# Partial sums of the down weights: two runs at five-unit spacing with whole transfers, instead of even spacing with half transfers

### Which function is being tuned?

```python
n1 = rmsnorm(x, norm_mix_g);  proj = n1 @ w_in            # x: 256 rows x 2048
mix = concat(mlstm(...), rglru(...));  x = x + mix @ w_out
n2 = rmsnorm(x, norm_ffn_g)
gate, up = split(n2 @ w_up)                               # w_up: 2048 x 11264
gate = causal_dwconv(gate, ffn_conv_w, ffn_conv_b)        # three taps
x = x + (silu(gate) * up) @ w_down                        # w_down: 5632 x 2048
y = rmsnorm(x, norm_final_g)
```

### What was edited?

It replaces the even spacing by a fixed one and writes both programs as a loop over two runs of nine iterations (72 units each). Within a run the 14 sums belong to units 1, 6, 11, ... 66; the last three iterations (24 units) carry none. A sum's load is one transfer of 1 MB, and its store is one of 1 MB. Both are issued *ahead* of a unit's load, not behind it: ahead of the load of unit u in SUMS_AT stand, in this order, the store of the sum before (SUMS_GAP = 5 units earlier) and the load of this one. The store waits for the whole sum. DVE does the first part of a sum right after the split of unit u and the second after the split of unit u + 1. The wait of the first part for earlier stores is left out for the first sum of a run, and DVE waits at the end of each run for all stores of it.

```diff
-UP_UNITS = 2 * RING * (UP_ITERS - 1)
-SUMS_AT = [1 + (UP_UNITS - 9) * t // (2 * PAIRS - 1) for t in range(2 * PAIRS)]
-SUMS_STORE = 6
+RUN_UNITS = 2 * RUN_ITERS * RING
+SUMS_AT = tuple(range(1, 71, 5))
+SUMS_GAP = 5
...
-            def load_group(group, view, col, behind=None):
+            def load_group(group, view, col, ahead=None):
                 for s in range(RING):
+                    if ahead:
+                        ahead(s)
                     load(group, s, view[s, :, :, bass.ds(col, COLS)],
                          raw[:, s, :].rearrange("p (c n) -> p c n", c=CH))
-                    if behind:
-                        behind(s)
...
-            def load_for_sums(t, row):
-
-                run, q = divmod(t, 2 * RUN_PAIRS)
+            def load_for_sums(run, q):
+
                 half, i = divmod(q, RUN_PAIRS)
-                k = run * RUN_TILES + (RING + 2 * i) + row
-                if t:
-                    sp.wait_ge(t_summed, T_SUMS * (t - 1) + (T_SUMS if row else 1))
-                sp.dma_start(s_raw[:, row * HALF:(row + 1) * HALF], down_rows[k, :, half * HALF:(half + 1) * HALF]).then_inc(t_raw_landed, 16)
-
-            def store_sums(t, part):
-
-                sp.wait_ge(t_summed, T_SUMS * t + (T_SUMS if part else 1))
-                sp.dma_start(sums_dram[t, :, part * HALF:(part + 1) * HALF], s_raw[:, (2 + part) * HALF:(3 + part) * HALF]).then_inc(t_stored, 16)
+                src = down_rows[bass.ds(run * RUN_TILES + (RING + 2 * i), 2), :, half * HALF:(half + 1) * HALF]
+                sp.dma_start(s_raw[:, 0:2 * HALF].rearrange("p (k n) -> p k n", k=2), src.rearrange("k p n -> p k n")).then_inc(t_raw_landed, 16)
+
+            def store_sums(run, q):
+
+                t = run * len(SUMS_AT) + q
+                dst = sums_dram[bass.ds(t, 1)].rearrange("t p n -> p (t n)")
+                sp.wait_ge(t_summed, t * T_SUMS + T_SUMS)
+                sp.dma_start(dst, s_raw[:, 2 * HALF:4 * HALF]).then_inc(t_stored, 16)
...
-            for j in range(1, UP_ITERS):
+            with sp.Fori(0, RUNS) as run:
+                for it in range(RUN_ITERS):
+                    for g in range(2):
+
+                        def sums_of(s, unit=(2 * it + g) * RING):
+                            if unit + s - SUMS_GAP in SUMS_AT:
+                                store_sums(run, SUMS_AT.index(unit + s - SUMS_GAP))
+                            if unit + s in SUMS_AT:
+                                load_for_sums(run, SUMS_AT.index(unit + s))
+
+                        load_up(run * RUN_ITERS + (it + 1), g, sums_of)
+            for j in range(RUNS * RUN_ITERS + 1, UP_ITERS):
                 for g in range(2):
-
-                    def sums_of(s, unit=(2 * (j - 1) + g) * RING):
-                        here = unit + s
-                        for part in range(2):
-                            if here + 1 - part in SUMS_AT:
-                                load_for_sums(SUMS_AT.index(here + 1 - part), part)
-                            if here - SUMS_STORE - part in SUMS_AT:
-                                store_sums(SUMS_AT.index(here - SUMS_STORE - part), part)
-
-                    load_up(j, g, sums_of)
+                    load_up(j, g)
             load_body(G_DOWN, w_down, 0, 0)
-            sp.wait_ge(t_stored, 32 * 2 * PAIRS)
+            sp.wait_ge(t_stored, 16 * 2 * PAIRS)
...
-            def weight_sums(t, first):
-
+            def weight_sums(run, q, first):
+
+                t = run * len(SUMS_AT) + q
                 if first:
-                    dve.wait_ge(t_raw_landed, 32 * t + 32)
-                    if t:
-                        dve.wait_ge(t_stored, 32 * t)
+                    dve.wait_ge(t_raw_landed, t * 16 + 16)
+                    if q:
+                        dve.wait_ge(t_stored, t * 16)
...
-            for j in range(UP_ITERS - 1):
...
-                        for part in range(2):
-                            if here - 1 - part in SUMS_AT:
-                                weight_sums(SUMS_AT.index(here - 1 - part), part == 0)
...
+            with dve.Fori(0, RUNS) as run:
+                for it in range(RUN_ITERS):
+
+                    def split_and_sum(n, group, unit=2 * it * RING):
+                        for s in range(RING):
+                            split_units(group, [s])
+                            here = unit + n * RING + s
+                            if here in SUMS_AT:
+                                weight_sums(run, SUMS_AT.index(here), True)
+                            if here - 1 in SUMS_AT:
+                                weight_sums(run, SUMS_AT.index(here - 1), False)
...
+                dve.wait_ge(t_stored, run * (16 * len(SUMS_AT)) + 16 * len(SUMS_AT))
+            for j in range(RUNS * RUN_ITERS, UP_ITERS - 1):
+                up(j, ACT_SLOTS + 2 * (j - UP_ITERS), lambda n, group: split_units(group))
```

More of the change, by code:

```diff
@@ L458, in _, with load_up @@
                     load_body(b + (G_OUT + half * OUT_BODIES), w_out, b * RING, half)
-            def load_up(j, g, behind=None):
-                load_group(j * 2 + (G_UP + g), up_v, j * COLS + g * D_FF, behind)
+            def load_up(j, g, ahead=None):
+                load_group(j * 2 + (G_UP + g), up_v, j * COLS + g * D_FF, ahead)
             for g in range(2):
@@ L1311, in up @@
                 gate_post(j * 2 + (n_up + 2), j + 1)
-            for j in range(UP_ITERS - 1):
[L1315 to L1318, removed]
-                        for part in range(2):
-                            if here - 1 - part in SUMS_AT:
-                                weight_sums(SUMS_AT.index(here - 1 - part), part == 0)
[L1323 to L1327, removed]
+            with dve.Fori(0, RUNS) as run:
[8 more added lines that the diff above has]
+                                weight_sums(run, SUMS_AT.index(here - 1), False)
+                    j, pair_n = run * RUN_ITERS + it, it - RING // 2
                     up(j, run * RUN_SLOTS + (2 * it if pair_n < 0 else RING + PAIR_SLOTS * pair_n), split_and_sum)
```

### What did one profiled run look like?

One profiled execution on the slowest core, in us unless ns is written; L12 is line 12 of the kernel. 1 busy time (PEld: TensorE's weight loads), 2 busy tenths in 40 slices (PEclk: granted clock), 3 DMA queues, 4 the chain that ended last, 5 costly groups with the idle time before them and its releaser, 6 DMA issues.

```text
span 1147.2 us, 16318 instructions
## 1 busy us (share of the span) xinstructions
PE 1116.9 (97%) x5938; PEld 957.2 (83%) x5938; DVE 876.6 (76%) x1144; ACT 623.4 (54%) x794; POOL 50.9 (4%) x44
## 2 busy tenths in 40 slices
PE   8999999999999999999999999999999999999897
PEld 8888888888888887888888888787887888888785
DVE  6677585775857677887778777887777798989896
ACT  7655474564847543444335343443434487857883
POOL 0100000000000000000000000000000000000002
PEclk9999999999999999999999999999999999999999
DMA  8766657566456588989989998889888899879983
GB/s 253 228 170 202 170 147 223 152 197 176 162 187 205 163 274 274 306 277 326 316 268 294 307 317 298 291 277 313 302 272 302 283 310 337 313 262 308 350 321 117
DMA packets 186727, 293.94 MB, mean 256 GB/s; under 512 B 9228, under 2 KB 151824, under 8 KB 182976
## 3 DMA queue, kind: packets, MB, share of 16 engines
q1 hardware_dynamic: 185664, 291.15, 77.8%
q0 software_dynamic: 448, 1.78, 0.5%
q10 hardware_dynamic: 576, 0.53, 0.1%
HBM read 261.96 MB, written 31.46 MB: 256 GB/s over the span
## 4 chain that ended last, share of the span: by engine, by line
PE 58%; DVE 20%; DMA 14%; ACT 4%; issue 2%; SPq 1%; ACTq 0%; DVEq 0%
PE ps L1430 24%; PE ps L1565 13%; PE ps L1432 12%; DVE w L838 7%; DMA raw<-w_up_dram 7%; PE ps L1614 3%; ACT w L510 3%; DVE fc L1261 2%; PE ps L1427 2%; DMA raw<-sums 2%; DVE w L1172 2%; DMA sums<-s_raw 2%; DVE s_w L1172 2%; DVE s_raw L1294 1%; PE ps L1428 1%
## 5 line engine op out<-in xcount | busy, mean ns | idle before, releaser
L1430 PE MATMUL ps<-xT,w 128*128 128x512 f32 x2048 | 729.6, 400 | 15.8 <-DVE w L838 15.8
L1432 PE MATMUL ps<-xT,w 128*128 128x256 f32 x2048 | 576.9, 282 | 0.0
L510 ACT ACTIVATE w<-raw 128x1024 fp32r<-128x1024 f32 (+3 forms) x377 | 392.1, 1058 | 337.8 <-PE ps L1432 162.2
L838 DVE TENSOR_TENSOR w<-raw,w 128x1024 fp32r<-128x1024 f32 x332 | 406.3, 1239 | 202.4 <-ACT w L510 202.0
L1430 PEld LDWEIGHTS ps<-xT,w 128*128 128x128 f32 x2048 | 387.9, 189 | 111.0 <-DVE w L838 19.1
L1432 PEld LDWEIGHTS ps<-xT,w 128*128 128x128 f32 x2048 | 390.3, 191 | 0.3
L1565 PE MATMUL ps<-w,aT 128*128 128x512 f32 x768 | 176.4, 390 | 2.8 <-DVE aT L844 2.8
L1565 PEld LDWEIGHTS ps<-w,aT 128*128 128x128 f32 x768 | 143.5, 188 | 33.9 <-DVE w L838 3.5
L1614 PE MATMUL ps<-s_w,s_act 128*128 128x512 f32 x336 | 79.9, 393 | 1.6 <-DVE s_act L1172 1.6
L1614 PEld LDWEIGHTS ps<-s_w,s_act 128*128 128x128 f32 x336 | 62.8, 188 | 16.4 <-DVE s_act L1172 2.9
L510 ACT ACTIVATE fs<-fc 128x512 f32<-128x512 f32 x22 | 13.9, 633 | 113.6 <-DVE fc L1261 113.6
(11 more groups left out here) (178 smaller groups left out, 645.9 us busy)
## 6 DMA issues: line engine op xcount, KB each, us to landing
raw<-w_up_dram SPq DMA_DIRECT2D x176, 512.0 KB, 6.6
raw<-w_in_dram SPq DMA_DIRECT2D x92, 512.0 KB, 3.9
s_raw<-w_down_dram SPq DMA_DIRECT2D x72, 512.0 KB, 6.6
sums<-s_raw SPq DMA_DIRECT2D x56, 512.0 KB, 7.6
raw<-w_down_dram SPq DMA_DIRECT2D x44, 512.0 KB, 6.1
raw<-w_out_dram SPq DMA_DIRECT2D x32, 512.0 KB, 4.2
s_raw<-sums SPq DMA_DIRECT2D x16, 1024.0 KB, 7.2
raw<-sums SPq DMA_DIRECT2D x12, 1024.0 KB, 7.1
```

The lines of the kernel that those rows point to most:

```text
L510: return sc.activation(out_, in_, fn, **kw)
L838: v.tensor_tensor(w[:, s, :, 1, :], raw[:, s, :].rearrange("p (c n) -> p c n", c=CH), w[:, s, :, 0, :], ALU.subtract).then_inc(lo_ready, 1)
L1430: mm(full, w[:, s, c, 0, cut], xT[:, kt, :, :].rearrange("p a n -> p (a n)"), start=kt == 0, stop=False)
L1432: ins = mm(rest, w[:, s, c, 1, cut], xT[:, kt, 0, :], start=False, stop=kt == KT - 1)
```

### What were the times without the change?

| | us |
|---|---|
| median of three runs | 1152.9 |
| lowest and highest | 1148.99 and 1154.28 |
| the profiled execution | 1148.99 |
| its span, first to last instruction | 1147.2 |
| mean granted TensorE clock, as a share of full speed | 0.991 |

### What was predicted before the run?

PE, 97% busy, was taken as the bound, with transfers second in the up stage. Stalls of 67.4 us in place of 30.1 add 37.3 to 1149.0, giving 1186.3; 3.9 to the median makes 1190 us, range 1148 to 1235.

### What happened to the run time?

Run time went up by 6.0%.

The changed kernel takes 1219.2 us in the median (1217.8 to 1225.6, 4 runs) against 1150.95 (1148.9 to 1154.3, 4 runs): the ratio is 1.060, 95% interval 1.055 to 1.065. It is 68 us slower, where 37 were forecast. The range of 1148 to 1235 holds it, by being wide; the likeliest case's own range of 1177 to 1195 doesn't.

What follows compares the result with a forecast made beforehand.

Steps and rivals of the forecast that it cites:

- the likeliest case: Up stage: store-to-landing time of 9.2 to 9.9 us behind a burst gives 1177 to 1195 us in all.
- a chain with a period above PE's time: Up stage: each burst waits on the last; 15.8 us per five units against PE's 13.9.
- the gate work's part: Last unit of an iteration: `gate_post` and silu between two splits add 5.6 us to the period.
- nothing moved: Rival, up stage: the bursts are absorbed, 1148 to 1158 us; chance 0.13.
- large transfers won: Rival, up stage: store and load pass side by side, 12.1 us faster, 1141; chance 0.12.
- the queue was the bound: Rival, up stage: at 261 GB/s the queue itself limits, 84 us slower, 1237; chance 0.15.
- X: Burst in the up stage: time from the store's issue to the landing of unit u + 5, taken as 9.7 us.
- The loops: Up stage programs: loops in place of written-out programs cost nothing, as DVE's registers and branches lie in its waits for ACT.
- The count of places: Up stage: eight periods meet every place of an iteration once, 22.0 us of stall; 26/8 of that is 71.5.
- 4.1 us of slack: Up stage: lead of 2.0 us used up once a run, taken off 71.5 to give 67.4 us.
- Nothing for the clock: Up stage: no loss added for PE's lower clock after stalls, since the next stall is shorter by as much.
- SP held up by the sums while the queue is not: Up stage: sign against the forecast, SP held up by the sums long before the queue is.

Runs made afterwards that it cites:

- the written-out kernel: The changed kernel with both programs of the up stage written out instead of looped over two runs: 1209.9 us, ratio 1.050.

### Why was the prediction right, and where it was not?

**The mechanism** was right in the main: the burst directly ahead of every fifth unit load closes a chain with a period above PE's time. It stands in the chain of waits with a store every 16.9 us. Moving the store out of the burst gave back 19 to 25 us, and giving PE six units for the same burst brought the time down to 1169.0. Its sign, its place and the gate work's part (6.0 us for 5.6) were as forecast, and the three rivals by which nothing moved, large transfers won, or the queue was the bound fell. DMA is at 7 to 8 tenths, and equal transfers at equal rate differ by 34 us. How much of the loss is the burst's bytes and how much the wait for the whole sum ahead of it stays open: no run took that wait out of the changed kernel.

**The size** was off: the stage lost 565.5 - 467.0 = 98.5 us, where the sum had 67.4. The steps:

- *X*, taken as 9.7, is 10.8 us. I took the rate of a full queue for the whole burst and counted only the bytes ahead. It moves at 266 GB/s from 473 to 477 us and at 338 only after, and three more unit loads share the queue. The 261 GB/s of the earlier trace rows came after 4 us with little under way (71 and 11 GB/s from 411 to 415 us), too; I read them as the upper bound of X and not as part of each burst. Eight periods take 141.2 us for 133.3; 26/8 x 7.9 = 25.7 us. Some 0.3 us of X are SP's issuing in the looped form.
- *The loops*, costed at nothing. I named DVE's waits as their cover, but the jump back comes behind the last unit of an iteration, where nothing covers: 5.5 us. The profile names no cause for the stand. What fits is the Trainium skill (Runtime: NRT & Kernel Launch, Instruction fetch mechanics): a taken branch to a target outside of the small window held on chip makes the engine wait for code to be fetched. The queue that the profile names q14, instruction, carries 0.26 MB for 0.15 MB in the written-out kernel, which agrees, but no row ties the wait to it.
- *The count of places.* 67.4 + 25.7 + 5.5 = 98.6 against 98.5 is closer than the sum deserves. It took 3.25 gate works and 3.25 `up_post`s for the 26 bursts, but they meet 2 (unit 31 of each run) and 4 (units 11 and 51). At 15.8 us a period that is 427.2 - 361.7 = 65.5 us of stall and not 71.5, and the 4.1 us of slack taken off happen to make up for most of it. By the stores' times, the 26 gaps lose 452.6 - 361.7 = 90.9 us, the gap across the jump 25.8 - 19.5 = 6.3, and what lies outside of them 1.3.
- *Nothing for the clock* fits these gaps, although 21 us more of full-speed work are lost at the lower level: PE's slow work after a stall lies inside the period.
- *The rule to batch transfers* to at least 1 MiB (the Trainium skill, DMA: Bandwidth & Descriptors, Bandwidth) brought nothing measurable here: with halves in the same places 1225.1, with whole ones 1219.2.
- *SP's wait for the whole sum* was in the sum as 1.25 us of the period. It deserved a part of its own: alone, in the kernel before, it costs 34 us. One sign named against the forecast, SP held up by the sums while the queue is not, did come in part: the queue runs empty for 1 us in each of the two waits in the slices above.

Of the signs named, the first 18 iterations were to take 26.0 us each and the last three 22.3. One more line of DVE's timeline gives them:

```profile
907.26 0.69 DVE L1252 TENSOR_TENSOR fg<-fg,rB 128x512 f32<-128x512 f32 x1
```

They are (907.3 - 408.1)/18 = 27.7 and (973.6 - 907.3)/3 = 22.1 us. The unit load behind a burst was to land in some 9 us, and lands in 9.6. The others were to take 4 to 6; the three right behind it take about 10.

### What carries over to other kernels?

In a stream that one queue serves, cost a side transfer by what it puts directly ahead of the next load that matters and by what its issuer must wait for first: in the kernel before, halves that can start after half of the work were worth more than one transfer of the right size. Write down the chain from one such load to the next; when its period is above the consumer's time, each extra microsecond is paid at every turn. And put side work where the consumer's lead is largest: here, off the end of an iteration.

### What did the runs show of the hardware that I had not expected?

In stretches of 2 us, the burst of 2.6 MB that began on an empty queue moved at 260 to 272 GB/s in its first 6 us with the store first, and at 217 to 260 in the first 4 us with the load first; after that both moved at 298 to 428. In the second case the DMA engines were 83 to 89% busy meanwhile. A jump back over a long loop body held SP for 6.2 us and DVE for 5.5.
